# The order of work in a hybrid attention and convolution mixer: taps, weight splits, mean and variance products moved

**Trace summary.** One profiled execution on the slowest core, in us unless ns is written; L12 is line 12 of the kernel. 1 busy time (PEld: TensorE's weight loads), 2 busy tenths in 40 slices (PEclk: granted clock), 3 DMA queues, 4 the chain that ended last, 5 costly groups with the idle time before them and its releaser, 6 DMA issues.

```text
span 1970.5 us, 33792 instructions
## 1 busy us (share of the span) xinstructions
PE 1920.6 (97%) x13276; PEld 1767.3 (90%) x13276; DVE 1229.4 (62%) x1651; ACT 943.1 (48%) x1291; POOL 63.7 (3%) x98
## 2 busy tenths in 40 slices
PE   7999999999999999999999999999999999989998
PEld 7999899989998988999899998899989998868997
DVE  5666765665545646555656689766565555767655
ACT  5444544454445645444544457644454446345443
POOL 0000100000000000000100000100000000020000
PEclk9999999999999999999999999999999999999999
DMA  7545455445553135555544443555545543334552
GB/s 257 201 181 192 148 199 190 183 150 192 191 193 128 65 116 205 192 191 192 192 186 182 154 140 110 225 193 191 192 169 194 192 181 118 129 111 178 192 192 96
DMA packets 61119, 338.94 MB, mean 172 GB/s; under 512 B 6816, under 2 KB 7200, under 8 KB 32640
## 3 DMA queue, kind: packets, MB, share of 16 engines
q1 hardware_dynamic: 59040, 330.00, 45.2%
q0 software_dynamic: 2016, 8.06, 1.2%
HBM read 336.98 MB, written 1.05 MB: 172 GB/s over the span
## 4 chain that ended last, share of the span: by engine, by line
PE 90%; DVE 5%; ACT 3%; issue 1%; DMA 1%; POOL 1%; SPq 0%; DVEq 0%; ACTq 0%; POOLq 0%
PE X L1456 56%; PE Y L1456 33%; ACT hiA L536 1%; DVE xl L1004 1%; DMA rawA<-in_wa 1%; DVE loA L977 1%; POOL rstd L441 0%; ACT xh L567 0%; DVE h L1037 0%; DVE arena L1276 0%; DVE xs L1030 0%; PE Y L1826 0%; PE X L1490 0%; PE X L1488 0%; DVE arena L1422 0%
## 5 line engine op out<-in xcount | busy, mean ns | idle before, releaser
L1456 PE MATMUL X<-xh,hiA 128*128 128x256 f32 x2592 | 728.7, 281 | 5.6 <-DVE xl L1004 5.0
L1456 PE MATMUL X<-xl,hiA 128*128 128x256 f32 x2592 | 725.4, 280 | 0.0
L1456 PE MATMUL X<-xh,loA 128*128 128x256 f32 x2592 | 724.8, 280 | 0.0
L977 DVE TENSOR_TENSOR loA<-rawA,hiA 128x2048 fp32r<-128x2048 f32 x221 | 506.4, 2291 | 280.1 <-ACT hiA L536 280.0
L1456 PEld LDWEIGHTS X<-xh,hiA 128*128 128x128 f32 x2592 | 489.2, 189 | 15.0 <-issue 3.9
L1456 PEld LDWEIGHTS X<-xl,hiA 128*128 128x128 f32 x2592 | 488.9, 189 | 6.6
L1456 PEld LDWEIGHTS X<-xh,loA 128*128 128x128 f32 x2592 | 488.9, 189 | 0.0
L536 ACT ACTIVATE hiA<-rawA 128x2048 fp32r<-128x2048 f32 (+1 forms) x234 | 424.2, 1813 | 66.0 <-PE Y L1456 33.7
L1456 PE MATMUL Y<-hiB,act_hh 128*128 128x512 f32 x704 | 278.7, 396 | 2.8 <-DVE act_hl L1090 2.8
L1456 PE MATMUL Y<-hiB,act_hl 128*128 128x512 f32 x704 | 278.6, 396 | 0.0
L1456 PE MATMUL Y<-loB,act_hh 128*128 128x512 f32 x704 | 278.5, 396 | 0.0
(11 more groups left out here) (239 smaller groups left out, 2064.8 us busy)
## 6 DMA issues: line engine op xcount, KB each, us to landing
rawA<-in_wa SPq DMA_DIRECT2D x221, 1024.0 KB, 5.4
rawB<-in_wb SPq DMA_DIRECT2D x181, 512.0 KB, 3.5
row_gain<-in_rows POOLq DMA_DIRECT2D x8, 512.0 KB, 7.4
arena<-in_gla POOLq DMA_DIRECT2D x1, 1280.0 KB, 10.2
h<-in_x SPq DMA_DIRECT2D x2, 512.0 KB, 4.4
rawA<-in_wa SPq DMA_DIRECT2D x2, 512.0 KB, 6.8
out<-h SPq DMA_DIRECT2D x2, 512.0 KB, 2.7
arena<-in_pool POOLq DMA_DIRECT2D x1, 768.0 KB, 9.6
```

What stands on the lines that cost most here:

```text
L977: nc.vector.tensor_tensor(loA[p][:, :], rawA[p][:, :], hiA[p][:, :].bitcast(f32), ALU.subtract).then_inc(a_lo, 1)
L1456: return say(nc.tensor.matmul(*args, **kw))
```

**Starting point.**

- time, median of 3 runs: 1971.58 us (1971.49 to 1972.35)
- profiled execution: 1972.35 us, span 1970.5 us
- TensorE matmul busy: 1920.6 us (97%)
- VectorE busy: 1229.4 us (62%)
- ScalarE busy: 943.1 us (48%)
- GpSimd busy: 63.7 us (3%)
- chain that ended last: TensorE 90%, VectorE 5%, ScalarE 3%
- waits of TensorE, 1130 to 1245 us: 0.8, 0.7, 0.5, 0.3 and 0.2 us
- stalls of VectorE, 1165 to 1221 us: 0.56 and 0.34 us, both for ScalarE

**Task.**

```python
def stick_breaking_attention(q, k, v):          # 8 heads of 64
...
        z = jnp.einsum('bhqd,bhkd->bhqk', qb, kb).astype(jnp.float32) * scale
        mask = jnp.arange(t1)[None, :] < jnp.arange(t0, t1)[:, None]
        log_1m = jnp.where(mask, jax.nn.log_sigmoid(-z), 0.0)
        rest = lax.cumsum(log_1m, axis=3, reverse=True) - log_1m
        w = jnp.where(mask, jnp.exp(jax.nn.log_sigmoid(z) + rest), 0.0)
        outs.append(jnp.einsum('bhqk,bhkd->bhqd', w.astype(vb.dtype), vb))
...
def even_mixer(h, w_in, w_out, dw_w, dw_b, ln_g, ln_b):
    proj = h @ w_in
    q, k, v, u, gate = jnp.split(
        proj, [SB_WIDTH, 2 * SB_WIDTH, 3 * SB_WIDTH, 3 * SB_WIDTH + CONV_CH], axis=-1)
    a_out = merge_heads(stick_breaking_attention(
        split_heads(q, SB_HEADS), split_heads(k, SB_HEADS), split_heads(v, SB_HEADS)))
    c = u * jax.nn.sigmoid(gate)
    c = causal_depthwise_conv(c, dw_w, dw_b)     # 512 channels, 31 taps
    c = jax.nn.silu(layer_norm(c, ln_g, ln_b))
    return jnp.concatenate([a_out.astype(h.dtype), c], axis=-1) @ w_out
```

**Change tried.** In the hybrid mixer alone, the order of the same operations is changed on three engines. On VectorE the numbers of taps between the splits and softplus steps change, the last taps come ahead of the low parts of pairs 0 and 1, the split of tile `a + 11` comes ahead of the centring, and the low parts of pairs 2 and 3 behind it. On ScalarE the copies of pair 2, the splits of tiles `a + 10` and `a + 11` and the square of the layer norm come earlier. On TensorE `rest` of pair 2 comes behind the first two weighings, `means` ahead of the first row tile, `variances` into the middle of that tile, and `roots` behind it.

```diff
--- before.py
+++ after.py
@@ -814,31 +814,31 @@
                 split_A(a + 7, (a + 7) % 2)
                 exp_parts(1)
                 log_parts(1)
+                pair_in(2)
                 split_A(a + 8, (a + 8) % 2)
-                pair_in(2)
                 weights(0)
                 split_A(a + 9, (a + 9) % 2)
                 exp_parts(2)
                 log_parts(2)
                 pair_in(3)
+                split_A(a + 10, (a + 10) % 2)
                 weights(1)
-                split_A(a + 10, (a + 10) % 2)
                 value_in(0)
                 exp_parts(3)
                 value_in(1)
                 log_parts(3)
                 pair_hi(0)
                 pair_hi(1)
+                split_A(a + 11, (a + 11) % 2)
                 warm(ACT.Exp)
                 weights(2)
                 weights(3)
-                split_A(a + 11, (a + 11) % 2)
+                act.wait_ge(scen_done, CONV_TILES)
+                nc.scalar.activation(s_sq[:, :, :], s_acc[:, :, :], ACT.Square, scale=512.0 ** -0.5
+                                     ).then_inc(ssq_done, 1)
                 pair_hi(2)
                 pair_hi(3)
                 warm(ACT.Silu)
-                act.wait_ge(scen_done, CONV_TILES)
-                nc.scalar.activation(s_sq[:, :, :], s_acc[:, :, :], ACT.Square, scale=512.0 ** -0.5
-                                     ).then_inc(ssq_done, 1)
                 split_A(a + 12, (a + 12) % 2)
                 for c in range(CONV_TILES):
                     act.wait_ge(sxn_done, c + 1)
@@ -1314,35 +1314,33 @@
                 gate(3)
                 conv(4, (0, 1))
                 split_A(a + 5, (a + 5) % 2)
-                conv(4, (0, 1, 2))
+                conv(13, (0, 1, 2))
                 split_A(a + 6, (a + 6) % 2)
                 conv(14, (0, 1, 2, 3))
                 softplus(0)
-                conv(3, (0, 1, 2, 3))
+                conv(4, (0, 1, 2, 3))
                 split_A(a + 7, (a + 7) % 2)
                 conv(8, (0, 1, 2, 3))
                 softplus(1)
-                conv(2, (0, 1, 2, 3))
                 split_A(a + 8, (a + 8) % 2)
                 conv(12, (0, 1, 2, 3))
                 split_A(a + 9, (a + 9) % 2)
-                conv(8, (0, 1, 2, 3))
+                conv(10, (0, 1, 2, 3))
                 softplus(2)
-                conv(8, (0, 1, 2, 3))
                 split_A(a + 10, (a + 10) % 2)
-                conv(8, (0, 1, 2, 3))
+                conv(14, (0, 1, 2, 3))
                 softplus(3)
-                conv(4, (0, 1, 2, 3))
+                conv(CONV_W * CONV_TILES, (0, 1, 2, 3))
                 pair_lo(0)
                 pair_lo(1)
-                conv(CONV_W * CONV_TILES, (0, 1, 2, 3))
-                pair_lo(2)
-                pair_lo(3)
+                split_A(a + 11, (a + 11) % 2)
+
                 dve.wait_ge(smean_psum, 1)
                 for c in range(CONV_TILES):
                     nc.vector.scalar_tensor_tensor(s_acc[:, c, :], X[:, 0, 0:TOKENS], -1.0 / 512, s_acc[:, c, :],
                                                    ALU.mult, ALU.add).then_inc(scen_done, 1)
-                split_A(a + 11, (a + 11) % 2)
+                pair_lo(2)
+                pair_lo(3)
                 n = s["norm_mid"]
                 dve.wait_ge(ms_done, s["square_mid"] + TT)
                 nc.vector.tensor_scalar(ms_eps[:, n:n + TT], X[:, 1, 0:2 * TT:2], EPS, None, ALU.add
@@ -1963,10 +1961,10 @@
                 pair_products(a + 8, 3, lambda: pair(z_products, 2))
                 pair(rest, 1)
                 values(a + 9, 1, lambda: pair(z_products, 3))
-                pair(rest, 2)
                 pe.wait_ge(sv_done, TT)
                 pair(weigh, 0)
                 pair(weigh, 1)
+                pair(rest, 2)
                 pair(rest, 3)
 
                 def means():
@@ -2001,16 +1999,17 @@
 
                     pair(weigh, 2)
                     pair(weigh, 3)
-                    means()
+                    variances()
                     pe.wait_ge(cat_lo, SB_PAIRS)
 
+                means()
                 for j in range(4):
                     wait_A(a + 10 + j)
                     pe.wait_ge(cat_lo, 2 * j + 2)
                     row_tile(a + 10 + j, 2 * j, 2, D, x_of, y_half, j == 0, j == 3, marks=j == 3,
-                             between=(last_pairs, roots, None, None)[j])
+                             between=(last_pairs, None, None, None)[j])
                     if j == 0:
-                        variances()
+                        roots()
 
             def gla(s):
                 a, b = s["a"], s["b"]
```

**After the run.** Change in run time: +0.56%.

The changed kernel took 1979.97 us (median of 5 runs, 1979.74 to 1982.69), against 1971.49 us for the kernel before (5 runs, 1969.91 to 1972.35). The ratio is 1.0056, with a 95% interval of 1.0045 to 1.0067: slower, by 11 us by the ratio and 8.5 us by the medians. The two differ because all sixteen runs on record of the changed kernel count in the ratio; their median is 1982.1 us (1979.74 to 1984.36). The two profiled executions differ by 1979.7 - 1970.5 = 9.2 us.

The account below looks back on a forecast made before the run. TensorE, 97% busy, was taken to bound the span, with VectorE full too in the mixer. The means' start moving from 1220.8 to 1222.4 plus 4.4 us of products behind them gave +6.0 us: 1977.4 us, range 1974.3 to 1980.3.

Parts of the forecast that it names:

- taps of one tile in a row: VectorE's convolution taps in the hybrid mixer: chained on one tile 0.52 us each, alternated between tiles 0.41 us.
- delay the splits: Nine taps ahead of one VectorE split push later splits by 4 to 5 us, delaying TensorE by about 3 us.
- the two chained blocks: VectorE's new blocks of 13 and 14 taps: 26 chained taps where there were 8, +2.0 us of VectorE.
- the covering work of 4.4 us: Half a row tile and two weighings, before ahead of the mean products, now follow them: 2.81 + 1.57 = +4.4 us.
- Behind them TensorE has work enough to cover the square, the root and the centring: After the mean products, TensorE's remaining work hides the layer norm's next steps; no time was added for them.
- The start of the means: The mean products need the last tap, so their start moves from 1220.8 to 1222.4 in the mixer.
- the hold-up of VectorE's last softplus: TensorE's rest products, delayed by late splits, hold back VectorE's last softplus: about +1.2 us, last tap near 1222.4.

**Why the prediction had the direction right and the size too small.**

**The main cause.** The change moves the layer norm's mean products from behind half a row tile and two weighings to in front of them. The mean products need VectorE's last convolution tap, and VectorE was as full as TensorE there. Before, TensorE spent 4.5 us of other products while the last taps ran. Now it stands still there, and the 4.5 us come afterwards. With this one call moved in the kernel before, and nothing else, TensorE idled 5.4 us in front of the means and the kernel took 1980.75 us, +0.42% (interval 0.25 to 0.59). Its mixer, measured from the first transposition to the first copy out of the last row tile, was 7.4 us longer in the profiled execution; the whole change makes it 9.2 us longer.

**Two causes that each would do, and overlap.** The new tap numbers put nine more taps in front of one weight split and run two tiles in chains. Alone they cost +0.32% (0.21 to 0.43), 6.6 us in that run's mixer, at most 0.8 of them by a fall of the clock that the profiled execution of the changed kernel doesn't have at that place. The new order without them cost +0.48% (0.34 to 0.62), 9.5 us in the mixer. The whole change is +0.56% (0.45 to 0.67). The intervals overlap, so the times don't rank the two causes. The traces put the order first: with the old tap numbers all of the cost is still there, and with the taps alternated, where the last tap ended as early in the mixer as before and TensorE's waits for low parts were 0.4 us, the mixer was still 6.2 us longer. The costs don't add, because whatever TensorE loses ahead of the last tap comes off the wait for that tap: with the old numbers its waits for low parts fell by 3.9 us and the wait for the last tap rose from 2.0 to 5.2 us.

**The steps of the prediction that held.** It said that taps of one tile in a row cost 0.52 us and alternated ones 0.41, that this would delay the splits, and that TensorE would wait about 3 us for them. It waited 3.9 us, and with alternated taps 0.4 us. It said that the two chained blocks would cost VectorE 2.0 us, and the taps from the first of them on were busy for 36.4 us in place of 34.4. It said that the covering work of 4.4 us would now come behind the means, and it does.

**The steps that failed.** The forecast was 1977.4 us, +5.9 us (its sum gave 6.0), with a range up to 1980.3. By the traces the change cost 9.2 us. By the ratio it cost 11 us, a time of 1982.5 us beyond the range's end, as is the median of all sixteen runs, 1982.1; the median of five, 1979.97, lies just inside. The mechanism at the means was right, and three terms were missing or too small.

- "Behind them TensorE has work enough to cover the square, the root and the centring" was wrong by 1.0 us. VectorE's split of the third row tile's weights stands in its program in front of the products with the root. With the tile order shifted, TensorE freed that split's buffer only at 1236 us. The split waited 4.75 us, the products started 3.8 us after the root, and the third row tile waited 1.0 us. With the split moved behind those products the wait vanished and the mixer was 1.2 us shorter.
- The largest missing term is the clock. The sum priced TensorE's new idle time at its own length. It also cost speed: behind the 2.0 us wait the granted clock fell to 0.50, and the means and the half tile took 1.7 us longer. With 17 dummy transposes in the gap the clock stayed at 1.00 and 1.6 us of that came back from the means to the second row tile, in one profiled execution; the times don't resolve it. The Trainium skill ("TensorE: Matmul & The Clock Gate", section "What's actually happening") says that a monitor of how busy the array has been sets its clock to one of two rates; the trace agrees, with 1.00 ahead of the gap and 0.50 behind it.
- The start of the means was a term of the right kind but too small: +1.6 us was forecast and 2.8 us measured, counted from the mixer's start (86.66 before, 89.44 after). The part of it that was mis-sized is the hold-up of VectorE's last softplus, +1.2 us in the sum and 2.2 us measured, and its cause was wrong. The prediction put it down to TensorE's delay by the late splits. With the old tap numbers in the changed kernel TensorE waited for no low part, and the last softplus waited the same 2.2 us; so it did with alternated taps. It waits for the rest products of pair 2, which the change puts behind the first two weighings (1.6 us) and behind two waits that the sum didn't have: 1.0 us for ScalarE's weights of the second pair, now behind a 1.9 us weight copy, and 0.7 us for the values, which the rest products had covered.

Together 2.8 + 4.5 + 1.7 + 1.0 us, less the 0.3 us wait for the root that vanished, is 9.7 us, against 9.2 measured; the 0.5 us between them are not attributed.

**What stays open.** The new place of the rest products was not tried by itself. With the whole new order and the old tap numbers the mixer was 2.1 us longer than with the means moved alone (9.5 against 7.4 us), so that is what the rest of the new order added there, and how it divides between the rest products and ScalarE's order isn't known. How often the clock falls behind a given gap isn't settled either: behind the 2.2 us wait for a low part it stayed at 1.00 in the profiled execution of the changed kernel, and fell in those of two kernels with the same wait (the new tap numbers alone, and the change with the dummy transposes).

**What to carry to other kernels.**

Work that an engine can do without waiting belongs in front of the product that waits for a full engine, not behind it. If it is moved behind, its whole length is lost while the engine idles (4.5 us here), even where the late operation starts no later. Ahead of removing a small wait, look at what the moved instruction itself waits for: here waits of 1.7 us were traded for 8.9. When two delays lie on either side of one join, measure each alone, since the join hides part of what comes ahead of it. And price an idle gap of TensorE above its length where its clock may fall behind it: 1.7 us on top of a gap of 2.0 us here.

**What the runs showed of the hardware.**

- A tap that needs the result of the one just before it on VectorE, joined by a semaphore, takes 0.52 us (6.21 / 12), and with another tile's tap in between 0.40 us (4.83 / 12), for 128x256 f32.
- A gap of 2.0 us in a stream of products that had run at full clock was enough for the granted clock to fall to 0.50 about a microsecond after the products resumed; in the 5.2 and 5.4 us gaps of two other kernels it fell before the products resumed (0.84 and 0.87 over the gap), it was at 0.50 for the means and the start of the tile, and the means took 3.78 us instead of 1.99. One gap of 2.2 us was followed by full clock in one kernel (5.87 us for the tile behind it) and by a slow stretch in another (7.40 us).
